# A job that multiplies with the high part of its weights first: the low part moved to the end of the job

## The chip, the cores and the metric

The kernel runs on one core of a Trainium2 chip. The metric is the time of one execution on the device, in microseconds (us); several runs are made and their median counts.

In what follows PE is TensorE, the matrix engine; PEld is its loading of stationary operands; DVE is VectorE; ACT is ScalarE; POOL is GpSimd; SP is the engine that issues most of the DMAs.

## The reference, cut to what matters

Two transformer blocks run one after the other over 512 tokens of width 1024, in float32. The first block has two layers with three kinds of attention and a mixture of 16 experts. The second has four dense gated feed-forward parts (ffn0 to ffn3), a pooling mixer and a dilated attention. What the change touches is the same in all of them, a product of activations with a weight matrix:

```python
h = silu(einsum('nd,edf->enf', xt, w_gate)) * einsum('nd,edf->enf', xt, w_up)   # experts
y = einsum('enf,efd->nd', h * gates, w_down)
f = (silu(h @ w_gate) * (h @ w_up)) @ w_down                                    # dense
u = h @ w_in; q = h @ w_q; k = hk @ w_k; v = hk @ w_v; mix @ w_o                # projections
```

## The kernel before

**Products in three parts.** PE works on a reduced float32 format (fp32r), so each factor is split into a high part, rounded to fp32r, and a low part, the rest. A product is made of three matmuls that accumulate in one PSUM bank: high weight by high activation (L397), high weight by low activation (L398), low weight by high activation (L399). The helper `three` issues them.

**Jobs.** A job makes one output tile of 128 x 512: for each of its K slices of 128 rows (8, in the down products of the dense parts 11, in a few jobs 2 or 4) it issues the three matmuls. Jobs come in pairs, s = 0 and 1; each s has its own slot of weight buffers (`w_stage`, `w_hi`, `w_lo`; RING = 2) and in general its own PSUM bank. There are some 550 jobs.

**Weights.** For each job SP loads a weight tile into `w_stage` once its slot is free. ACT copies it to `w_hi` (L695, `split` on ACT; it waits for the DMA and for `acc_full`, the end of the job that last used the slot) and raises `w_hi_done`. DVE then writes `w_lo` = `w_stage` - `w_hi` (L968) and raises `w_split`, for which SP waits too before it loads the slot's next tile. `begin`, at the head of a job, makes PE wait for `w_split` of its tile and for `acc_free` of its bank.

**Slices that come late.** The activations' high and low parts (`xs_hi`, `xs_lo` from the residual stream, L1326 or L1030; `h_hi`, `h_lo` from the hidden layer, L1184 and L1186) are made slice by slice by ACT and DVE. A job that starts before all of them exist is given `waits`, and then waits before each slice for its count. These are the first job of each layer, of each part (`first_jobs`) and of the pooling's output, and the first job of each group of down products (the down jobs with s = 0 carry the wait too). The last `h_lo` of a group is made by DVE only after the group's last up job has ended: DVE does `w_lo` of the next tile first, then four operations on the hidden tile.

**Other work inside a job.** `first_jobs` passes `before`: in front of the last slice of its first job PE sums the squares for a norm (`norm_sums`, L447), and in front of the fifth slice of its second job it spreads the reciprocal norm over the partitions (`spread`, L464), for which DVE must have computed it. Every engine works its own list in order.

Of the kernel before, what the change touches and what calls it, by code (L numbers as in the profile page):

```python
# [26 lines left out]
RING = 2  # L27
# [21 lines left out]
def build_program(nc, a, out):  # L49
# [4 lines left out]
    with ExitStack() as ctx:  # L54
        cursor = [(nc.sbuf_base + 63) // 64 * 64]

        def sb(name, shape, dt=F32):
            size = int(np.prod(shape[1:])) * 4
            t = nc.alloc_sbuf_tensor_at(name, shape, dt, offset=cursor[0])
            cursor[0] += (size + 31) // 32 * 32  # L60
            assert cursor[0] <= nc.sbuf_usable_end, name
            return t
# [11 lines left out]
        w_hi, w_lo = sb("w_hi", [P, RING, SLOT], F32R), sb("w_lo", [P, RING, SLOT], F32R)  # L74
# [54 lines left out]
        ps = ctx.enter_context(nc.psum_tensor("ps", [P, 8, T], F32))  # L129
# [6 lines left out]
        w_hi_done = sem("w_hi_done")  # L136
        w_split = sem("w_split")
# [256 lines left out]
        def _(pe):  # L394
            def three(o, lh, ll, rh, rl_, start, stop):

                pe.matmul(o, lh, rh, start=start, stop=False)  # L397
                pe.matmul(o, lh, rl_, start=False, stop=False)  # L398
                return pe.matmul(o, ll, rh, start=False, stop=stop)  # L399

            def begin(jp, s, ap, b):
                pe.wait_ge(w_split, 2 * jp + s + 1 + RING)
                pe.wait_ge(acc_free[b], ap + 1)

            def job(jp, s, ap, b, hi, lo, K=KD, M=P, waits=None, before=None):


                begin(jp, s, ap, b)
                for k in range(K):
                    if before is not None:  # L410
                        before(k)
                    if waits is not None:
                        pe.wait_ge(waits[0], waits[1] + k + 1)
                    last = three(ps[0:M, b, :], w_hi[:, s, k * M:k * M + M], w_lo[:, s, k * M:k * M + M],
                                 hi[:, k, :], lo[:, k, :], k == 0, k == K - 1)
                last.then_inc(acc_full, 1)

            def turn(n, b, N, bank):
# [94 lines left out]
            with pe.Fori(0, L) as l:  # L513
                j, c = l * JL, l * AL
                for i in range(4):
                    job(j + i // 2, i % 2, c + i // 2, i % 2, xs_hi, xs_lo, M=64 if i == 3 else P,
                        waits=(xs_ready, l * 16) if i == 0 else None)
                job(j + 2, 0, c + 2, 0, xs_hi, xs_lo)
                job(j + 2, 1, c + 2, 1, xs_hi, xs_lo, M=68)
                pe.wait_ge(const_landed, 144)  # L520
                turn(2 * l, 0, P, 5)
# [9 lines left out]
                for i in range(4):  # L531
                    pe.wait_ge(acc_free[(i + 1) % 2], c + 8 + (i + 1) // 2 + 1)
                    for k in range(2):
                        if i == 0:
                            pe.wait_ge(c_ready, l * 3 + k + 1)
                        m = i * 2 * P + k * P
                        last = three(ps[:, (i + 1) % 2, :], w_hi[:, 1, m:m + P], w_lo[:, 1, m:m + P],
                                     cs_hi[:, k, :], cs_lo[:, k, :], k == 0, k == 1)
# [7 lines left out]
                for i in range(2):  # L546
                    pe.wait_ge(acc_free[(i + 1) % 2], c + 11 + (i + 1) // 2 + 1)
                    for t in (2 * i, 2 * i + 1):
                        last = three(ps[:, (i + 1) % 2, 256 * (t % 2):256 * (t % 2) + 256],
                                     cs_hi[:, 2, t * P:t * P + P], cs_lo[:, 2, t * P:t * P + P],  # L550
                                     w_hi[:, 1, 10 * P:12 * P], w_lo[:, 1, 10 * P:12 * P], True, True)
# [24 lines left out]
                for k in range(KD):  # L576
                    pe.wait_ge(xs_ready, l * 16 + 8 + k + 1)
                    last = three(ps[0:E, 1, :], wr_hi[:, k * E:k * E + E], wr_lo[:, k * E:k * E + E],
                                 xs_hi[:, k, :], xs_lo[:, k, :], k == 0, k == KD - 1)
                last.then_inc(acc_full, 1)  # L580
                hold(pe, logits_copied, l + 1)
                for t in range(NT):
                    last = pe.transpose(ps[:, STAT, t * E:t * E + E], gates_t[:, t * P:t * P + P], ident[0:E, 0:E])
# [10 lines left out]
                for t in range(NT):  # L594
                    last = pe.transpose(ps[0:E, STAT, t * P:t * P + P], rt[:, 0, t * E:t * E + E], ident[:, :])
# [1039 lines left out]
```

## Time and profile before

| | |
|---|---|
| median of 3 runs | 4156.84 us (4155.61 to 4161.99) |
| the profiled execution, span from its first to its last instruction | 4159.4 us |
| PE busy | 3868.9 us, 16340 matmuls |
| DVE busy | 2006.2 us |
| ACT busy | 1267.0 us |
| granted TensorE clock, mean | 0.910 |

The page gives no time of the profiled execution beside its span. In the rows below a time is in us from the start of the span; "[0.85 <-DVE h_lo L1186]" at the end of a row means that the engine was idle for 0.85 us before it and that this instruction of DVE ended the wait. The ends of matmuls are modelled: a matmul is shown as about 0.39 us long while the next one starts after 0.23 us, so the pace is read from the starts. A clock of 1.00 is 2.4 GHz, 0.50 is 1.2 GHz.

### The profile page before, as it was taken

What the parts mean: (1) busy time and instruction counts of PE and PEld (TensorE: products, weight loads), DVE (VectorE), ACT (ScalarE), POOL (GpSimd) and SP (SyncE); (2) the same over time, 40 slices, a digit from 0 to 9 for tenths busy, and PEclk for the clock granted to TensorE, in tenths of its full rate; (3) what the DMA queues carried; (4) which work ended last, traced back from release to release, by engine and by line L of the source; (5) the groups of instructions that cost most, each with busy time, mean ns of one, the idle gap of its engine ahead of it and who ended that gap; (6) DMA issues with size and microseconds to landing.
All of it is one profiled execution on the core that took longest, in us unless ns stands there. A gap on an engine that the chain in (4) does not pass through costs nothing.

```text
span 4159.4 us, 49828 instructions
## 1 busy us (share of the span) xinstructions
PE 3868.9 (93%) x16340; PEld 3011.1 (72%) x16340; DVE 2006.2 (48%) x3440; ACT 1267.0 (30%) x1972; POOL 164.5 (4%) x167
## 2 busy tenths in 40 slices
PE   8888999998899899997999888998999898988998
PEld 6546788886656688886888666887788676766886
DVE  4774433444683444445545455444634444345444
ACT  4543222223543222223222222222322344442221
POOL 0001000001001000001000100001000100000000
PEclk9657999998857899998999898999999899998999
DMA  3001233331100133331223122322323321112322
GB/s 119 25 1 41 92 99 102 103 99 62 58 1 31 64 101 101 105 101 64 91 92 103 59 71 68 99 91 86 112 95 98 110 76 37 55 46 66 98 94 81
DMA packets 86955, 322.17 MB, mean 77 GB/s; under 512 B 11344, under 2 KB 12752, under 8 KB 86192
## 3 DMA queue, kind: packets, MB, share of 16 engines
q1 hardware_dynamic: 82800, 301.95, 22.7%
q0 software_dynamic: 4032, 18.68, 1.4%
q8 instruction: 65, 1.06, 0.1%
q14 instruction: 58, 0.48, 0.0%
HBM read 314.23 MB, written 6.36 MB: 77 GB/s over the span
## 4 chain that ended last, share of the span: by engine, by line
PE 85%; DVE 8%; DVEq 3%; ACT 2%; issue 2%; DMA 0%; ACTq 0%; SPq 0%; POOLq 0%
PE ps L397 24%; PE ps L399 24%; PE ps L398 24%; PE ps L474 4%; PE ps L490 4%; PE ps L480 2%; PE ps L447 1%; DVE w_lo L968 1%; DVE tmp L1338 1%; DVE xs_lo L1326 1%; ACT w_hi L695 1%; PE ps L464 1%; DVEq L1343 1%; DVEq L1031 1%; PE ps L559 1%
## 5 line engine op out<-in xcount | busy, mean ns | idle before, releaser
L968 DVE TENSOR_TENSOR w_lo<-w_stage,w_hi 128x1024 fp32r<-128x1024 f32 (+3 forms) x552 | 694.7, 1259 | 1525.4 <-ACT w_hi L695 1522.5
L397 PE MATMUL ps<-xs_hi,w_hi 128*128 128x512 f32 x3056 | 1229.6, 402 | 119.1 <-DVE xs_lo L1326 75.3
L399 PE MATMUL ps<-xs_hi,w_lo 128*128 128x512 f32 x3056 | 1218.2, 399 | 0.0
L398 PE MATMUL ps<-xs_lo,w_hi 128*128 128x512 f32 x3056 | 1217.5, 398 | 0.0
L695 ACT ACTIVATE w_hi<-w_stage 128x1024 fp32r<-128x1024 f32 (+3 forms) x552 | 597.3, 1082 | 1831.6 <-PE ps L399 1818.4
L397 PEld LDWEIGHTS ps<-xs_hi,w_hi 128*128 128x128 f32 x3056 | 583.5, 191 | 281.0 <-issue 69.0
L399 PEld LDWEIGHTS ps<-xs_hi,w_lo 128*128 128x128 f32 x3056 | 584.4, 191 | 134.6
L398 PEld LDWEIGHTS ps<-xs_lo,w_hi 128*128 128x128 f32 x3056 | 585.8, 192 | 129.4
L397 PE MATMUL ps<-h_hi,w_hi 128*128 128x512 f32 x1216 | 478.4, 393 | 6.8 <-DVE h_lo L1186 6.8
L399 PE MATMUL ps<-h_hi,w_lo 128*128 128x512 f32 x1216 | 477.4, 393 | 0.0
L398 PE MATMUL ps<-h_lo,w_hi 128*128 128x512 f32 x1216 | 476.6, 392 | 0.0
L397 PEld LDWEIGHTS ps<-h_hi,w_hi 128*128 128x128 f32 x1216 | 228.5, 188 | 60.8 <-DVE h_lo L1186 10.2
L399 PEld LDWEIGHTS ps<-h_hi,w_lo 128*128 128x128 f32 x1216 | 228.6, 188 | 51.7
L398 PEld LDWEIGHTS ps<-h_lo,w_hi 128*128 128x128 f32 x1216 | 228.8, 188 | 51.2
L695 ACT ACTIVATE rotated<-ps 32x512 f32<-32x512 f32 (+1 forms) x200 | 118.1, 591 | 60.5 <-PE ps L399 57.8
L1186 DVE TENSOR_TENSOR h_lo<-hidden,h_hi 128x512 f32 (+1 forms) x152 | 105.2, 692 | 21.6 <-issue 4.9
L474 PE MATMUL ps<-heads 64*128 64x128 f32 (+2 forms) x192 | 113.2, 697 | 1.8 <-ACT index_relu L853 1.8
L775 ACT ACTIVATE silu<-tmp 128x512 f32<-128x512 f32 x88 | 55.6, 632 | 192.7 <-DVEq L1161 192.7
L480 PEld LDWEIGHTS ps<-ident,prob 128*128 128x128 f32 x272 | 43.9, 201 | 93.9 <-issue 49.1
L480 PE MATMUL ps<-ident,prob 128*128 128x128 f32 x272 | 86.9, 427 | 19.2 <-DVE prob L1081 19.2
L695 ACT ACTIVATE prob_t<-ps 128x256 f32<-128x256 f32 (+3 forms) x128 | 50.9, 397 | 173.6 <-PE ps L480 173.6
L352 POOL TENSOR_TENSOR sum<-squares 128x512 f32<-128x512 f32 x16 | 22.7, 1422 | 1882.3 <-ACT squares L707 1882.3
(257 smaller groups left out, 3314.5 us busy)
## 6 DMA issues: line engine op xcount, KB each, us to landing
w_stage<-in_f_gu SPq DMA_DIRECT2D x174, 512.0 KB, 3.5
w_stage<-in_w_gu SPq DMA_DIRECT2D x128, 512.0 KB, 3.5
w_stage<-in_f_dn SPq DMA_DIRECT2D x64, 704.0 KB, 4.0
w_stage<-in_w_dn SPq DMA_DIRECT2D x64, 512.0 KB, 3.5
w_stage<-in_w_in SPq DMA_DIRECT2D x28, 512.0 KB, 3.6
w_stage<-in_d_qk SPq DMA_DIRECT2D x24, 512.0 KB, 3.5
w_stage<-in_w_out SPq DMA_DIRECT2D x16, 512.0 KB, 3.5
gate_bcast<-gates_scratch POOLq DMA_DIRECT2D x32, 256.0 KB, 3.3
```

The source lines that it names most:

```text
L397: pe.matmul(o, lh, rh, start=start, stop=False)
L398: pe.matmul(o, lh, rl_, start=False, stop=False)
L399: return pe.matmul(o, ll, rh, start=False, stop=stop)
L447: last = pe.matmul(ps[:, STAT, 0:8], sum2[:, at] if m is None else sq[:, m % 2, at], pick[:, 8 * q:8 * q + 8], start=m is None and q == 0 ...
L464: last = pe.matmul(ps[:, b, q * P:q * P + P], small[:, 4 * i + q:4 * i + q + 1].to_broadcast([P, P]), ident[:, :], start=True, stop=True)
L474: last = pe.matmul(ps[:, b + at // T, at % T:at % T + w], q[i], k, start=True, stop=True)
L480: last = pe.transpose(ps[:, bank + i // 4, (i % 4) * P:(i % 4) * P + P], probs[:, n % ring, i * P:i * P + P], ident[:, :])
L490: last = pe.matmul(o, un["v"][i], probs_t[:, i * P:i * P + P], start=(i == 0), stop=(i == nb - 1))
L695: copy = lambda o, i: nc.scalar.activation(o, i, ACT.Copy)
L775: nc.scalar.activation(sg[:, :], tmp[:, 0, :], ACT.Silu).then_inc(sg_ready, 1)
L968: tt(w_lo[:, s, 0:n], stage[:, s, 0:n], w_hi[:, s, 0:n].bitcast(F32), ALU.subtract).then_inc(w_split, 1)
L1186: tt(hs_lo[:, bass.ds(k, 1), :], h3, hs_hi[:, bass.ds(k, 1), :].bitcast(F32), ALU.subtract).then_inc(h_ready, 1)
```

## The change

`begin` waits for `w_hi_done` of the tile (ACT's copy) in place of `w_split` (DVE's subtraction). For each slice a job now issues the two matmuls with `w_hi`. After the last slice it waits for `w_split`, and then issues the matmuls with `w_lo`, one for each slice, as a run of K at its end. The number of matmuls is the same. The waits for slices and the work in `before` keep their places in the loop over slices, which is now the loop of the high part alone. The tiles for the latent projections and the router's weights, which call `three` outside of `job`, keep the old order.

```diff
             def begin(jp, s, ap, b):
-                pe.wait_ge(w_split, 2 * jp + s + 1 + RING)
+                pe.wait_ge(w_hi_done, 2 * jp + s + 1)
                 pe.wait_ge(acc_free[b], ap + 1)
...
                     if waits is not None:
                         pe.wait_ge(waits[0], waits[1] + k + 1)
-                    last = three(ps[0:M, b, :], w_hi[:, s, k * M:k * M + M], w_lo[:, s, k * M:k * M + M],
-                                 hi[:, k, :], lo[:, k, :], k == 0, k == K - 1)
+                    pe.matmul(ps[0:M, b, :], w_hi[:, s, k * M:k * M + M], hi[:, k, :], start=k == 0, stop=False)
+                    pe.matmul(ps[0:M, b, :], w_hi[:, s, k * M:k * M + M], lo[:, k, :], start=False, stop=False)
+                pe.wait_ge(w_split, 2 * jp + s + 1 + RING)
+                for k in range(K):
+                    last = pe.matmul(ps[0:M, b, :], w_lo[:, s, k * M:k * M + M], hi[:, k, :], start=False, stop=k == K - 1)
                 last.then_inc(acc_full, 1)
```

## Rows read from the trace of the kernel before

**Rows 1.** The page: the last chain's shares by engine; ACT's copies into w_hi.

```profile
PE 85%; DVE 8%; DVEq 3%; ACT 2%; issue 2%; DMA 0%; ACTq 0%; SPq 0%; POOLq 0%
...
L695 ACT ACTIVATE w_hi<-w_stage 128x1024 fp32r<-128x1024 f32 (+3 forms) x552 | 597.3, 1082 | 1831.6 <-PE ps L399 1818.4
```

**Rows 2.** PE's waits by releaser: total us, times, longest us.

```profile
PE ps L397 <- DVE xs_lo L1326: 75.3, 31, 17.8
...
PE ps L397 <- DVE w_lo L968: 20.0, 4, 10.5
...
PE ps L397 <- DVE h_lo L1186: 6.8, 8, 0.8
```

**Rows 3.** Timeline (start, us, engine line op): first matmuls of three consecutive expert jobs.

```profile
463.53 0.40 PE L397 MATMUL ps<-xs_hi,w_hi 128*128 128x512 f32 x1
...
469.12 0.39 PE L397 MATMUL ps<-xs_hi,w_hi 128*128 128x512 f32 x1
...
474.58 0.40 PE L397 MATMUL ps<-xs_hi,w_hi 128*128 128x512 f32 x1
```

**Rows 4.** Timeline: first down job of an expert group; the other seven alike.

```profile
513.31 0.40 PE L397 MATMUL ps<-h_hi,w_hi 128*128 128x512 f32 x1
...
518.47 0.69 DVE L1186 TENSOR_TENSOR h_lo<-hidden,h_hi 128x512 f32 x1
519.22 0.50 PE L397 MATMUL ps<-h_hi,w_hi 128*128 128x512 f32 x1 [0.85 <-DVE h_lo L1186]
```

**Rows 5.** Timeline: first down job of ffn0, its last slice, the next job.

```profile
2096.55 0.40 PE L397 MATMUL ps<-h_hi,w_hi 128*128 128x512 f32 x1
...
2102.04 0.69 DVE L1186 TENSOR_TENSOR h_lo<-hidden,h_hi 128x512 fp32r<-128x512 f32 x1
...
2104.25 0.40 PE L397 MATMUL ps<-h_hi,w_hi 128*128 128x512 f32 x1
```

**Rows 6.** Timeline: first job of ffn1 from slice 4 on, and its third job.

```profile
2523.45 0.80 PE L397 MATMUL ps<-xs_hi,w_hi 128*128 128x512 f32 x1 [1.47 <-DVE xs_lo L1326]
...
2524.10 2.43 DVE L1326 SCALAR_TENSOR_TENSOR xs_lo<-x,ngain,xs_hi 128x512 fp32r<-128x512 f32 x3
...
2527.62 0.99 PE L447 MATMUL ps<-pick,sum 128*128 128x8 f32 x8
...
2539.43 0.50 PE L397 MATMUL ps<-xs_hi,w_hi 128*128 128x512 f32 x1 [0.19 <-DVE tmp L1160]
```

**Rows 7.** Timeline: PE's wait before the third job of the dilated attention.

```profile
3339.86 0.57 PE L397 MATMUL ps<-xs_hi,w_hi 128*128 128x512 f32 x1 [2.35 <-DVE tmp L1038]
3340.24 0.63 PE L398 MATMUL ps<-xs_lo,w_hi 128*128 128x512 f32 x1
...
3343.22 0.52 PE L399 MATMUL ps<-xs_hi,w_lo 128*128 128x512 f32 x1
```

**Rows 8.** Timeline: first job of the pooling's output, and its last slice.

```profile
2454.26 0.47 PE L397 MATMUL ps<-xs_hi,w_hi 128*128 128x512 f32 x1 [2.39 <-issue]
...
2457.97 0.69 DVE L1472 TENSOR_TENSOR xs_lo<-tmp,xs_hi 128x512 fp32r<-128x512 f32 x1 [0.81 <-ACT xs_hi L695]
```

**Rows 9.** Timeline: the first job of the program.

```profile
7.97 1.04 ACT L695 ACTIVATE w_hi<-w_stage 128x1024 fp32r<-128x1024 f32 x1
...
10.52 0.79 PE L397 MATMUL ps<-xs_hi,w_hi 128*128 128x512 f32 x1 [10.52 <-DVE w_lo L968]
```

**Rows 10.** Timeline: the third expert job, behind the router.

```profile
430.90 1.06 ACT L695 ACTIVATE w_hi<-w_stage 128x1024 fp32r<-128x1024 f32 x1
...
433.37 0.79 PE L397 MATMUL ps<-xs_hi,w_hi 128*128 128x512 f32 x1 [4.39 <-DVE w_lo L968]
```

**Rows 11.** Timeline: the third job of the second layer.

```profile
998.45 0.49 PE L397 MATMUL ps<-xs_hi,w_hi 128*128 128x512 f32 x1 [0.71 <-DVE w_lo L968]
```

**Rows 12.** Two stretches: length, busy us (instructions) by engine, PEclk, DMA share, GB/s.

```profile
3340.10:3343.50 3.40, 3.40 (x9) 2.62 (x9) 3.31 (x5) 0.91 (x2) 0.00 (x0) 0.50 0.98 389
...
2456.10:2459.40 3.30, 3.30 (x17) 2.70 (x16) 1.66 (x3) 0.63 (x1) 0.00 (x0) 1.00 0.51 151
```

## The prediction

> **What bounds the kernel now.** I read the shares of the chain of waits on the page first: TensorE (PE) holds 85% of it, so only what delays or feeds PE counts [rows 1]. Next, PE's waits by releaser, to see what w_lo costs today. Over the whole span PE was held by w_lo four times, 20.0 us in total; by a slice of xs_lo from L1326 31 times, 75.3 us; and by a slice of h_lo eight times, 6.8 us [rows 2]. In the other 546 of some 550 jobs the low part is there before PE asks, so the new wait can free nothing in them. (The page counts 552 copies into w_hi, one a job but for the two latent tiles [rows 1].) Then the timeline, for the pace inside a job and for the places where a job starts before all its slices exist.
>
> A steady job is 24 matmuls back to back: 5.59 us in one slot, 5.46 us in the other, so 0.2329 and 0.2275 us each [rows 3]. Both hold the same three lines, eight times each, so the order of the lines inside a job doesn't set the pace; I price the permutation at nothing.
>
> Where slices are still being made, the interleaved order is a cover: PE does three matmuls for each slice it has, and they fill the time until the next one comes. The change keeps two for each slice and puts the third behind the last slice. Twenty-five jobs start like that: 8 first down jobs of the expert blocks, 8 of the dense blocks, 6 first jobs of a stage, 2 layer starts, and the first job of the pool's output. The question is what stands in front of the last slice.
>
> **Expert down jobs (8).** The job starts at 513.31 and PE has used up seven slices (21 matmuls) when h_lo of the last one ends at 518.47 + 0.69 = 519.16; PE waits 0.85 us and goes on at 519.22 [rows 4]. That slice hangs on DVE behind the up job before, which doesn't move. With the change PE has 14 matmuls to do, 14 x 0.2329 = 3.3 us, and waits 5.9 - 3.3 - the last matmul's tail = about 2.5 us. After the slice it has 2 + 8 matmuls left and not 3. Loss: 7 x 0.2329 = 1.63 us, eight times 13.0 us. Behind PE nothing absorbs it: the next wait of PE on this path is in the same place a quarter later.
> The Trainium skill ("TensorE: Matmul & The Clock Gate", section "Wait — 56ns, not 53.3ns?") gives 215.7 ns for a warm matmul of 512 columns; by that the eight tails would be 12.1 us, an estimate. The trace's 0.2275 to 0.2329 decides.
>
> **Dense down jobs (8).** Eleven slices. The job runs 33 matmuls in 2104.25 - 2096.55 = 7.70 us without a wait: PE reaches the last slice after 30 of them, 7.00 us in, and h_lo of it ended at 2102.04 + 0.69 = 2102.73, 6.18 us in [rows 5]. The cover has 0.8 us to spare today. With 20 matmuls ahead PE is there after 20 x 0.2333 = 4.67 us and goes on at 6.24, 1.57 us later (some 1.4 as the profile counts a wait, from the end of the matmul before). Then come 13 matmuls and the slower restart (the matmul that goes on after the expert job's wait is 0.1 us longer than the others [rows 4]): 6.24 + 0.1 + 13 x 0.2329 = 9.37, against 7.70. Loss 1.67, eight times 13.3 us.
>
> **First jobs of a stage (6).** Here the slices come from the residual loop, at half clock. In ffn1 PE starts slice 4 at 2523.45 and, three matmuls a slice, is through with slice 6 at 2527.62, where the sums of squares begin; slices 5 to 7 of xs_lo are made by 2524.10 + 2.43 = 2526.53 [rows 6]. With two a slice PE is through with slice 6 at about 2527.0, 0.65 us earlier. Behind the sums it has seven matmuls more than before: 1.63 us at full clock. And 0.19 us of a wait behind the second job goes, since PE comes later to it [rows 6]. 1.63 - 0.65 - 0.19 = 0.8 us each for ffn1, ffn2 and ffn3; 1.2 for ffn0, whose lead I put at one matmul. In dilated, the third job waits 2.35 us for DVE [rows 7]; that swallows the tail, and in pool DVE sets the pace too. I leave 0.2 and 0.3 there. Sum 4.1 us. Bounds: 1.6 (0.4 in four stages), and 12 if all the tails run at half clock (3343.22 - 3340.24 over seven, 0.426 us a matmul, [rows 7]: 7 x 0.426 - 0.84 = 2.1 in four stages, plus the clock of the sums).
>
> **Pool output (1).** The job starts at 2454.26; xs_lo of its last slice ends at 2457.97 + 0.69 = 2458.66 [rows 8]. Before, PE needs it after 21 matmuls, at about 2459.1: no wait. After 14 matmuls it is there at 2457.6 and waits: 7 x 0.23 - 0.42 + 0.1 = 1.3 us lost; bounds 0 and 1.6.
>
> **What is gained.** At the start w_hi ends at 7.97 + 1.04 = 9.01 and PE starts at 10.52 [rows 9]; it would start some 1.26 us earlier, 0.25 us behind w_hi as now behind w_lo. It works at half clock there, so 1.26 us are three matmuls, worth 0.7 later on: 0.7 to 1.26, I take 1.0. Behind the router, in both layers: w_hi ends at 431.96, PE starts at 433.37 behind w_lo [rows 10]: 0.7 to 1.26 each, and up to 1.6 more if the shorter pause spares the half clock that follows; I take 1.0 each, 2.0. At the second layer's start the tail (1.63 - 0.65) meets a wait of 0.71 us on w_lo, which goes, as it is shorter than DVE's operation [rows 11]: 0.3 lost, bounds -0.7 and 0.9. The sum of these gains can't be the 20.0 us of [rows 2]: of each such wait only DVE's one operation is skipped; ACT's copy and the DMA stay.
>
> **One wait more in each job.** ACT's split still waits for acc_full, so no buffer comes free sooner. Behind the new wait stand the job's low matmuls and all later jobs; in a steady job DVE's w_lo is done before the job starts, so it is passed. Its price: a job with eleven passed waits ran at 0.2333 [rows 5], jobs without at 0.2329 and 0.2275 [rows 3]. So between nothing and 33 x 0.0058 / 11 = 0.017 us a wait, 550 times 0 to 9.6 us. I take 0: 0.2333 is all but the slower of the two paces that jobs without such waits have.
>
> **The clock in the new stalls.** After one wait of 2.35 us the matmuls ran at 0.426 us, granted clock 0.50 (1.2 GHz), for eight matmuls: 8 x (0.426 - 0.23) = 1.6 us [rows 7, 12]. After another of 2.39 us it stayed at 1.00 (2.4 GHz) [rows 8, 12]. The new stall of 2.5 us is of that kind. I take one fall in the eight, 1.6 us; bounds 0 and 12.8.
>
> **Sum.** 13.0 + 13.3 + 4.1 + 1.3 + 0.3 + 1.6 - 1.0 - 2.0 = 30.6 us. The profiled span is 4159.4, 2.6 above the median of the runs (4156.84; 4155.61 to 4161.99); the page shows no time around the span. On the median: 4187.
>
> **Rivals.** (1) Not slower: the last slice is in time anyway. It decides at h_lo 3.3 us into the expert job and 4.7 into the dense one; [rows 4, 5] show 5.85 and 6.18, and the chain before it isn't touched. Then 26.3 and 1.6 go: 4159. Chance 0.07. (2) The clock falls at every expert stall: 30.6 + 7 x 1.6 = 41.8, so 4199; at the dense ones too, 4212. For it the 2.35 us wait, against it the 2.39 us one. Chance 0.10. By the Trainium skill (same page, section "Why this matters for your kernels") only idle gaps longer than any of these stalls should cost the clock, and then none would fall; the 2.35 us wait of this trace says otherwise. (3) The wait in mid-job is not free, or the row of low matmuls takes the slower pace in every job (half of 550 x 8 x 0.0054 = 12 us): 4197 to 4199. Against it [rows 3, 5]. Chance 0.06. (4) The starts win the whole 20.0 us of w_lo and not 3.0: 4170. Against it what precedes w_lo [rows 9, 10]. Chance 0.05. The forecast keeps 0.72.
>
> **The numbers.** Low end: 26.3 + 1.6 - 0.7 - 1.3 - 5.7 = 20, less 2 for the runs' spread: 4175, and rival 4 mostly outside. High end: 26.3 + 12 + 1.6 + 0.9 + 6 (half the clock's bound) - 2.1 = 45, so 4201, which takes in most of rivals 2 and 3. 0.2% is 8.3 us, about what a measurement can tell from no change. Faster 0.03 (rival 1 with every gain at its end), same 0.05, slower 0.92.
>
> **What would show it.** In the profile after: PE's waits on h_lo rise from eight to sixteen, about 2.5 us in the expert and 1.4 us in the dense blocks, some 31 us in all; the four waits on w_lo are gone or shorter; L399's matmuls stand in rows of eight or eleven; steady jobs keep 5.46 and 5.59 us. It is wrong if no wait on h_lo appears in the dense blocks, if steady jobs change length, or if PE waits for w_lo in mid-job.

## The result, and the profile after

The changed kernel takes 4208.1 us (median of 4 runs, 4207.9 to 4210.37), against 4156.51 us for the kernel before beside it (4 runs, 4155.61 to 4161.99): slower, ratio 1.0118, 95% interval 1.0104 to 1.0133, so +51.6 us where +30.6 was forecast. The sign and the places were right; the size was not, and 4208 lies above the range's end of 4201.

The spans of the two profiled executions are 4159.4 and 4206.2 us, 46.8 apart; the other 4.8 of the 51.6 are where these executions stand. A run's time is 1.7 us above its span where both are on record (after: 4207.9 and 4206.2), so after's profiled execution stands at its median, and before's some 4.6 us above its own. In the later rounds the kernel before had medians of 4159.6 to 4160.9 us over 70 runs; against these the loss would be 47 to 48.5 us, as in the traces. What follows splits the 46.8.

The page of the kernel after, its span, the shares of the chain of waits, and ACT's copies into w_hi (now L698; the lines behind the edit are three higher than before):

```profile
span 4206.2 us, 50276 instructions
...
PE 84%; DVE 8%; DVEq 3%; ACT 2%; issue 2%; ACTq 0%; DMA 0%; POOLq 0%
...
L698 ACT ACTIVATE w_hi<-w_stage 128x1024 fp32r<-128x1024 f32 (+3 forms) x552 | 597.3, 1082 | 1883.8 <-PE ps L418 1868.9
```

TensorE (PE) still holds the chain, as in [rows 1]. PE's waits by releaser (total us, times, longest us), which answer to [rows 2]:

```profile
PE ps L414 <- DVE xs_lo L1329: 85.2, 36, 17.8
...
PE ps L414 <- DVE h_lo L1189: 31.0, 16, 2.5
...
PE ps L414 <- DVE xs_lo L1201: 9.4, 1, 9.4
...
PE ps L414 <- ACTq L782: 7.1, 2, 3.6
```

The view has no wait on w_lo any more. In its place stand 9.4 us for the first activations and 7.1 us behind the routers: 16.5 of the 20.0 us stay. The waits on h_lo went from 8 to 16 and from 6.8 to 31.0 us.

A steady expert job, from the timeline (start, us), against [rows 3]: the first matmuls of three jobs, and the row of eight low ones.

```profile
461.52 0.41 PE L414 MATMUL ps<-xs_hi,w_hi 128*128 128x512 f32 x1
...
465.25 2.02 PE L418 MATMUL ps<-xs_hi,w_lo 128*128 128x512 f32 x8
467.11 0.39 PE L414 MATMUL ps<-xs_hi,w_hi 128*128 128x512 f32 x1
...
472.56 0.41 PE L414 MATMUL ps<-xs_hi,w_hi 128*128 128x512 f32 x1
```

5.59 and 5.45 us, as before. The first down job of an expert group, two of the eight, from the wait on the last slice to the start of the next job, against [rows 4]:

```profile
517.20 0.50 PE L414 MATMUL ps<-h_hi,w_hi 128*128 128x512 f32 x1 [2.47 <-DVE h_lo L1189]
517.54 0.39 PE L415 MATMUL ps<-h_lo,w_hi 128*128 128x512 f32 x1
517.77 2.02 PE L418 MATMUL ps<-h_hi,w_lo 128*128 128x512 f32 x8
519.62 0.39 PE L414 MATMUL ps<-h_hi,w_hi 128*128 128x512 f32 x1
...
652.48 0.80 PE L414 MATMUL ps<-h_hi,w_hi 128*128 128x512 f32 x1 [2.48 <-DVE h_lo L1189]
653.07 0.63 PE L415 MATMUL ps<-h_lo,w_hi 128*128 128x512 f32 x1
653.50 2.99 PE L418 MATMUL ps<-h_hi,w_lo 128*128 128x512 f32 x8
656.32 0.39 PE L414 MATMUL ps<-h_hi,w_hi 128*128 128x512 f32 x1
```

The waits are the same length, yet the ten matmuls behind them take 519.62 - 517.20 = 2.42 us in the one and 656.32 - 652.48 = 3.84 us in the other. The windows of these two stretches show why (busy us of PE, PEld, DVE, ACT and POOL with counts, then the granted clock, DMA share, GB/s):

```profile
652.48:655.90 3.42, 3.42 (x9) 2.71 (x10) 0.00 (x0) 0.00 (x0) 0.00 (x0) 0.54 0.32 77
517.20:520.61 3.41, 3.41 (x15) 2.82 (x16) 0.00 (x0) 0.79 (x1) 0.00 (x0) 1.00 0.23 77
```

Half clock (1.2 GHz) against full (2.4 GHz). Five of the eight expert stalls are followed by half clock, those at 652, 789, 926, 1636 and 1772 us; those at 517, 1500 and 1909 us are not.

The first down job of ffn0, against [rows 5]: a wait of 1.40 us where there was none, and none of the eight dense stalls is followed by half clock.

```profile
2125.90 0.69 DVE L1189 TENSOR_TENSOR h_lo<-hidden,h_hi 128x512 fp32r<-128x512 f32 x1
...
2126.64 0.50 PE L414 MATMUL ps<-h_hi,w_hi 128*128 128x512 f32 x1 [1.40 <-DVE h_lo L1189]
```

The first job of ffn1, against [rows 6]. PE now waits for a slice that it used to find ready (0.22 us at 2554.49), and the sums of squares (L450) run at half clock, 0.21 us a matmul, where they began at 2527.62 in [rows 6] and took 0.11:

```profile
2554.49 0.79 PE L414 MATMUL ps<-xs_hi,w_hi 128*128 128x512 f32 x1 [0.22 <-DVE xs_lo L1329]
...
2556.36 1.71 PE L450 MATMUL ps<-pick,sum 128*128 128x8 f32 x8
2557.92 3.56 PE L450 MATMUL ps<-pick,squares 128*128 128x8 f32 x16
2561.33 0.78 PE L414 MATMUL ps<-xs_hi,w_hi 128*128 128x512 f32 x1
```

The third job of the dilated attention waits 1.41 us where it waited 2.35 [rows 7]; the pool's output waits 1.00 us for its last slice [rows 8]; behind the router PE waits 3.56 us, not 4.39 [rows 10], and is now released by L782, ACT's release of the PSUM bank; the program's first matmul comes 1.16 us earlier than in [rows 9]:

```profile
3383.23 0.47 PE L414 MATMUL ps<-xs_hi,w_hi 128*128 128x512 f32 x1 [1.41 <-DVE tmp L1041]
...
2487.02 0.50 PE L414 MATMUL ps<-xs_hi,w_hi 128*128 128x512 f32 x1 [1.00 <-DVE xs_lo L1475]
...
430.96 0.79 PE L414 MATMUL ps<-xs_hi,w_hi 128*128 128x512 f32 x1 [3.56 <-ACTq L782]
...
9.36 0.79 PE L414 MATMUL ps<-xs_hi,w_hi 128*128 128x512 f32 x1 [9.36 <-DVE xs_lo L1201]
```

The largest single surprise is the start of ffn0. The windows from the first slice's arrival to the last matmul of the third job, first of the kernel before, then of the kernel after:

```profile
1963.82:1991.31 27.49, 24.77 (x103) 18.89 (x104) 16.55 (x26) 11.45 (x17) 7.91 (x7) 0.86 0.13 39
```

```profile
1983.09:2015.17 32.08, 29.46 (x103) 22.40 (x104) 16.74 (x27) 11.55 (x17) 7.87 (x7) 0.68 0.14 37
```

The same 103 matmuls keep PE busy for 4.69 us longer, at a mean clock of 0.68 and not 0.86. Some of this is the chance of one execution: in five further traces whose first job of ffn0 keeps the order of before (e1, e2, e3, e5 and e8 below) the same stretch takes 25.9 to 29.1 us, at 0.78 to 0.91. The 32.08 us lie outside that.

To place all of the 46.8 us I compared, job by job, when the last matmul of each of the 568 accumulations starts in two traces. Where the difference grows, time was lost. The table holds the growth in us, relative to the trace of before, for the kernel after and for the experiments below:

```
                        forecast  after    e2    e3    e4    e5    e6    e7    e8    e9
start and first router     -2.0   -2.0   -0.8   0.3  -1.7  -1.0  -1.2  -3.1  -6.5  -3.1
expert groups (8)          14.6   19.7   25.5   0.0  -0.1  13.0  -0.1  -0.1  -8.7  13.2
dense groups (8)           13.3   13.3    0.0  13.3   0.0   0.0   0.1   0.1   0.0  13.3
first jobs, ffn0            1.2    6.4    0.8   1.4   5.2  -1.8  -0.2   3.1   0.1   2.4
first jobs, other 5 stages  2.9    7.5    0.0  -2.2   7.6  -7.0   4.2  -3.7   0.0   1.1
pool's output               1.3    1.4    0.0   1.4   1.7   0.1   1.7   1.6  -0.1   1.3
all other                  -0.7    0.5    0.6   3.3   0.7  -2.8   2.5   3.4   2.1  -0.4
sum                        30.6   46.8   26.2  17.5  13.4   0.5   7.0   1.4 -13.1  27.7
```

(The forecast's 1.6 us for the clock stands with the expert groups, its second router with "all other".) A start that an experiment's edit doesn't touch still moves by up to 3 us from one execution to the next, the five together by up to 7.0 (e5), and "all other" by up to 3.4; the rows of the expert and the dense groups don't move. Each column is one execution: e3's was the slowest of its twelve and e5's the fastest, so their sums of 17.5 and 0.5 stand beside +13.7 and +10.1 by the medians. Of ffn0's 6.4 us in after, 1.8 lie in front of the first slice's arrival.

### The profile page after: what moved, and what is told of

The parts are those of the page before. It is cut to its first block, busy times and chain, and to the rows that moved or that the text cites. A ratio compares the mean times of both kernels' runs of the same rounds, so it can differ in the third digit from the quotient of the medians.

```text
span 4206.2 us, 50276 instructions
## 1 busy us (share of the span) xinstructions
PE 3884.5 (92%) x16340; PEld 3023.6 (72%) x16340; DVE 2006.6 (48%) x3440; ACT 1266.8 (30%) x1972; POOL 164.2 (4%) x167
## 4 chain that ended last, share of the span: by engine, by line
PE 84%; DVE 8%; DVEq 3%; ACT 2%; issue 2%; ACTq 0%; DMA 0%; POOLq 0%
PE ps L418 24%; PE ps L414 23%; PE ps L415 23%; PE ps L477 4%; PE ps L493 4%; PE ps L483 2%; PE ps L450 1%; ACT w_hi L698 1%; DVE w_lo L971 1%; DVE tmp L1341 1%; DVE xs_lo L1329 1%; DVEq L1346 1%; PE ps L467 1%; DVEq L1034 1%; PE ps L562 1%
## 5 line engine op out<-in xcount | busy, mean ns | idle before, releaser
L698 ACT ACTIVATE w_hi<-w_stage 128x1024 fp32r<-128x1024 f32 (+3 forms) x552 | 597.3, 1082 | 1883.8 <-PE ps L418 1868.9
L418 PE MATMUL ps<-xs_hi,w_lo 128*128 128x512 f32 x3056 | 774.6, 396 | 0.0
L418 PE MATMUL ps<-h_hi,w_lo 128*128 128x512 f32 x1216 | 304.9, 397 | 0.0
L698 ACT ACTIVATE rotated<-ps 32x512 f32<-32x512 f32 (+1 forms) x200 | 118.0, 590 | 60.5 <-PE ps L418 57.8
L698 ACT ACTIVATE prob_t<-ps 128x256 f32<-128x256 f32 (+3 forms) x128 | 50.8, 397 | 173.7 <-PE ps L483 173.7
```

The lines of the kernel that those rows point to most:

```text
L418: last = pe.matmul(ps[0:M, b, :], w_lo[:, s, k * M:k * M + M], hi[:, k, :], start=False, stop=k == K - 1)
L698: copy = lambda o, i: nc.scalar.activation(o, i, ACT.Copy)
```

## The experiments

Each was timed in five rounds beside the kernel before, whose median there was 4159.87 (e1 to e4), 4159.63 (e5 to e8) and 4160.85 us (e9 to e11). The ratios come with their intervals; the us are differences of medians. None leaves work out; where matmuls are added, their products are overwritten or not read.

**e1: the change without the 25 jobs that wait for slices.**

```diff
...
+                tail = waits is None
+                begin(jp, s, ap, b, w_hi_done if tail else w_split)
+                if tail:
+                    ...the order of the change...
+                    return
                 ...the order of before...
```

> The whole change (start on w_hi, wait for w_lo in mid-job, row of low matmuls at the end), but only in the some 525 jobs that don't wait for slices; the 25 jobs with waits keep the interleaved order and start on w_lo. Theory A (all of the loss comes from the 25 jobs: cover lost in front of the last slice, and TensorE's clock falling in the longer stalls): 0 to 1.5 us faster than before, from the two starts behind the router (0.5 us each in the trace of after), so about 4155.5. Theory B (the wait in mid-job or the row of low matmuls costs something in every job): 10 to 20 us slower than before, 4167 to 4177.

Ratio 1.0003 (0.9994 to 1.0012), +2.4 us. PE's waits on h_lo are those of before:

```profile
PE ps L397 <- DVE h_lo L1200: 6.7, 8, 0.8
```

The new wait and the row of low matmuls in 525 jobs cost nothing that can be measured, at most 5 us by the interval. Theory B falls.

**e2, e3, e4: only the new order, only in some of the 25 jobs** (all start on w_lo, as before).

```diff
+                tail = waits is not None and K == KD and hi is hs_hi   # e2: expert down jobs
+                tail = waits is not None and K == GK                   # e3: dense down jobs
+                tail = waits is not None and hi is xs_hi               # e4: stage and layer starts
```

> Low matmuls last only in the down jobs with waits of the eight expert groups; all else as before, and these jobs too start on w_lo. Theory A (lost cover and the clock): eight tails of 1.63 us, 13.0, and about 1.5 us for each stall behind which the clock is halved; in the trace of after that was five of eight, 7.5 us. 20.5 us slower, 4177; between 13 (no fall) and 25 (eight falls). Theory B (a cost in every job): 32 jobs instead of 550, so the 13.0 at most and little on top, 4170 or less. Theory C (the clock in the whole-program trace falls for another reason than these stalls): 13 us, with no half clock behind the stalls.

Ratio 1.0063 (1.0046 to 1.008), +27.4 us. The timeline shows one stall, with the row of low matmuls and the next job:

```profile
929.05 0.73 PE L416 MATMUL ps<-h_hi,w_hi 128*128 128x512 f32 x1 [2.47 <-DVE h_lo L1199]
929.57 0.63 PE L417 MATMUL ps<-h_lo,w_hi 128*128 128x512 f32 x1
930.00 3.19 PE L419 MATMUL ps<-h_hi,w_lo 128*128 128x512 f32 x8
933.03 0.39 PE L397 MATMUL ps<-h_hi,w_hi 128*128 128x512 f32 x1
```

Here all eight stalls are followed by half clock, which sets in within the first seven matmuls of the restart and slows about eight. The groups cost 25.5 us in the profile: 13.0 for the tails (the seven low matmuls of each job that moved behind its last slice) and 12.5 for the clock. The expectation had taken five falls from the trace of after; the 27.4 us lie at theory A's upper bound of 25, which the interval (19 to 33) takes in.

> Low matmuls last only in the down jobs with waits of the eight dense groups; all else as before. Theory A: eight times 1.67 us, 13.3 us slower, 4170, eight waits on h_lo of 1.4 us that are new, no half clock behind them. Theory B: less than that, as 13 of the 51 us would belong to other jobs; the waits of 1.4 us would have to be hidden somewhere, 4157 to 4165.

Ratio 1.0033 (1.0023 to 1.0043), +13.7 us; in the profile the dense groups cost 13.3, and PE's new waits are

```profile
PE ps L416 <- DVE h_lo L1199: 11.2, 8, 1.4
```

As theory A has it, with no half clock behind them. This trace shows something else, at the first job of the pool's output, which e3 leaves as it was. The wait in front of it is the one of [rows 8], which kept the full clock; here half clock follows it:

```profile
2460.48 0.77 PE L397 MATMUL ps<-xs_hi,w_hi 128*128 128x512 f32 x1 [2.39 <-issue]
```

```profile
2460.48:2463.42 2.94, 2.94 (x7) 2.37 (x8) 2.65 (x3) 0.80 (x2) 0.00 (x0) 0.50 0.32 125
```

In the same stretch the trace of before has 13 matmuls, at 1.00. This wait stands in all thirteen traces with 2.38 to 2.40 us; half clock followed it in five (e1, e3, e4, e6, e7) and not in eight. The 1.4 us of the table's row for the pool's output in e3, and the 1.6 in e7, are this clock; in after and e9 the clock stayed, and their 1.4 and 1.3 are the tail.

> Low matmuls last only in the first jobs of the six stages, of the two layers and of the pool's output (nine jobs); all else as before, start on w_lo. Theory A (lost cover, and half clock for longer since PE idles between the slices): the prediction had 5.7 us for these; the trace of after shows ffn0 8.0 less 3.3 for its down groups, ffn1 3.7, pool with its output 2.3, dilated 2.7, ffn2 and ffn3 0.2 and 0.7, so 12 to 16 us slower, 4169 to 4173, with longer stretches of half clock at these stage starts. Theory D (these starts cost what was predicted, and the rest is spread elsewhere): 5.7 us, 4162.

Ratio 1.004 (1.0026 to 1.0054), +16.9 us: theory A (12 to 16), not D (5.7). ffn0's start costs 5.2 us in this profile. Its window, over the same work as the two above:

```profile
1962.20:1994.88 32.68, 29.85 (x103) 22.42 (x104) 16.49 (x26) 11.42 (x17) 7.87 (x7) 0.68 0.12 34
```

The clock of 0.68 is that of after: it comes with the order of these jobs alone. The losses of e2 to e4 add up to 27.4 + 13.7 + 16.9 = 58.0, against 51.6 for the whole change with its early starts: within the intervals, the 25 jobs hold all of it.

**e5: e2 with useless work in the stall.**

```diff
...
+                for k in range(fill):      # 9 in the first down job of an expert group
+                    pe.matmul(ps[0:M, b, :], w_hi[:, s, 0:M], hi[:, 0, :], start=True, stop=True)
```

> The kernel with low matmuls last in the expert down jobs alone (26 us slower than before, half clock behind all eight stalls), and in front of the first down job of each of the eight groups nine useless matmuls whose product the job then overwrites: 72 matmuls of 0.23 us, 16.6 us of work. The last slice comes when it came, so they lie in the stall, which shrinks from 2.47 to about 0.4 us. Theory A (the half clock follows from PE standing idle): no half clock behind these waits, 8 x 1.6 = 13 us faster than without them, so 13 us slower than before, 4173. Rival (the clock there falls for the row of low matmuls or by chance, not for the idle time): 26 us slower than before still, 4186.

Ratio 1.0027 (1.0016 to 1.0038), +10.1 us instead of +27.4: 72 matmuls more, and 17 us less. The same group as in e2's rows:

```profile
918.25 2.26 PE L412 MATMUL ps<-h_hi,w_hi 128*128 128x512 f32 x9
...
924.16 0.50 PE L419 MATMUL ps<-h_hi,w_hi 128*128 128x512 f32 x1 [0.38 <-DVE h_lo L1205]
924.50 0.40 PE L420 MATMUL ps<-h_lo,w_hi 128*128 128x512 f32 x1
924.73 2.02 PE L422 MATMUL ps<-h_hi,w_lo 128*128 128x512 f32 x8
```

The row of eight takes 2.02 us and not 3.19; none of the eight waits of 0.38 us is followed by half clock. The groups cost 12.99 us: the eight tails, which the prediction had worked out as 13.0. So the half clock behind the stalls followed from PE standing idle, not from the row of low matmuls.

**e6: e4 with useless work between the slices.**

```diff
...
                         pe.matmul(..., w_hi[:, s, ...], lo[:, k, :], ...)
+                        if before is not None and k < K - 1:
+                            pe.matmul(ps[0:M, 5, :], w_hi[:, s, k * M:k * M + M], hi[:, k, :], start=True, stop=True)
```

> The kernel with low matmuls last in the nine jobs at stage and layer starts alone (about 17 us slower than before), and in the six first jobs of a stage one useless matmul into an unused PSUM bank behind the pair of each of the first seven slices, 42 in all. PE then does three matmuls a slice again while slices come, and the row of low ones is still behind the last slice. Theory A (in ffn0 and ffn1 the loss is mostly half clock that follows from the idle time between slices): ffn0's start costs about 1.6 us instead of 5.2, ffn1's 1.6 instead of 3.5, the others as they were or 0.7 more for the lead that goes: 9 to 12 us slower than before in all, 4169 to 4172. Rival (it is the tail alone, in whatever clock): 17 us or more, 4177.

Ratio 1.0021 (1.001 to 1.0032), +8.3 us instead of +16.9; the interval overlaps a little with that of e4. ffn0's start is back at before's length, with seven more matmuls in it:

```profile
1965.19:1992.75 27.56, 24.89 (x110) 19.17 (x111) 16.55 (x26) 11.46 (x17) 7.91 (x7) 0.92 0.15 41
```

The clock is 0.92 in place of 0.68. It is also above before's 0.86, which hides the tail: that is still there. So in this execution keeping PE busy took the clock's share of ffn0's loss away; e9 has less of it. At the other five stages the table's rows (4.2 against 7.6) point the same way, but lie within what untouched starts vary by, so there it is not shown stage by stage.

**e7: the change, with the cover kept in front of the last slice.**

```diff
...
                 for k in range(K):
+                    if waits is not None and k == K - 1:
+                        pe.wait_ge(w_split, 2 * jp + s + 1 + RING)
+                        ...the low matmuls of slices 0 to K - 2...
```

> The whole change, but in the 25 jobs with waits the low matmuls of all slices except the last are put in front of the last slice's wait. Theory A: the expert groups are back at waits of 0.85 us at full clock and the dense groups at none, so both cost nothing; at the stage starts the tail is gone but PE still idles between the slices, so some of the half clock stays, 2 to 8 us in all; the starts behind w_hi give 1.4 at the program's start and 0.5 behind each router. In all 0 to 6 us slower than before, 4159 to 4165. Rival (the stage starts lose by the tail alone): 2 us faster than before. Theory B (a wait or a row in every job costs): excluded by the run with the ungated jobs, and here it would be 10 us or more.

Ratio 1.0006 (0.9997 to 1.0015), +2.3 us. Expert and dense groups are at -0.1 and 0.1 us; ffn0's start still costs 3.1, as PE still idles between its slices (30.4 us from the first slice on, at a clock of 0.71). That is theory A; the rival's gain of 2 us lies outside the interval (-1.2 to +6.2).

**e8: the other way round, more cover than before.**

```diff
                 begin(jp, s, ap, b)                      # waits for w_hi_done
                 ...high by high, high by low of slice 0...
+                if k == 0:
+                    pe.wait_ge(w_split, 2 * jp + s + 1 + RING)
                 ...low by high; slices 1 to K - 1 in the order of before...
+            def two_jobs(jp, ap, waits, ahead=2):        # first two down jobs of an expert group
+                ...slices 0 to 6 of job s = 0; slices 0 and 1 of job s = 1...
+                pe.wait_ge(waits[0], waits[1] + KD)
+                ...slice 7 of job s = 0; slices 2 to 7 of job s = 1...
```

> The kernel before (interleaved order) with two edits: every job starts on w_hi and waits for w_lo behind its first two matmuls; and in each of the eight expert groups the first down job, once it has done seven slices, does two slices of the second down job before it waits for its last slice. By theory A more cover must give back what less cover lost: eight waits of 0.85 us and the slower restart go, 7.6 us; the starts give 1.4 and twice 0.5 us: 10 us faster than before, ratio 0.9976. Rival (PE's waits there are not on the path that sets the end; the next wait takes them up): 0 to 2.4 us faster, 0.9994 or more.

Ratio 0.9977 (0.9967 to 0.9987), 4149.22 us against 4159.63: faster than both kernels; 0.9976 was expected. The view of waits has no row for h_lo left, and the expert groups give 8.7 us, 1.1 each. The part of the change that gained (the start on w_hi) is kept; its order is reversed.

**e9: the whole change with the useless work of e5 and e6.**

```diff
+                for k in range(fill): ...                        # as e5
+                    if before is not None and waits is not None and k < K - 1: ...   # as e6
```

> The whole change in all 550 jobs, plus the useless matmuls of the two runs before: nine in front of the first down job of each expert group (72), and one behind the pair of each of the first seven slices in the six first jobs of a stage (42). Theory A (the change costs its lost tails, and what it cost beyond them is half clock that follows from PE standing idle): the tails remain, 13 for the experts, 13.5 for the dense groups, about 8 for the stage starts, less about 2.5 for the early starts: 30 to 34 us slower than before, 4190 to 4194, against 51.6 for the change without the useless work. Rival (the half clock isn't the difference): 50 us or more slower, 4210.

Ratio 1.0068 (1.0055 to 1.0081), +27.3 us where the bare change has +51.6. With 114 useless matmuls the change costs 24 us less, and what is left is close to the prediction's sum without its clock term (30.6 - 1.6 = 29.0), somewhat under the 30 to 34 expected; expert and dense groups stand at 13.2 and 13.3 in the profile. ffn0's start, with the same useless work as in e6, is less well off than there:

```profile
1972.37:2002.65 30.28, 28.00 (x110) 22.00 (x111) 16.78 (x27) 11.56 (x17) 7.91 (x7) 0.80 0.15 41
```

The clock is 0.80, between after's 0.68 and e6's 0.92. Most of after's loss there follows the clock, then, but what the useless work gives back differs from one execution to the next.

**e10, e11: e8 with useless work in the waits at the stage starts.**

```diff
+            def warm(n, w, x):
+                for _ in range(n):
+                    pe.matmul(ps[:, 5, :], w, x, start=True, stop=True)
                 ...in a stage's first job, in front of slice k...
+                    if stage is not None:                # e11; e10: 38, 13, 1, 2 for 70, 24, 2, 4
+                        warm((70 if stage == 'ffn0' else 24) if k == 0 else (2 if stage == 'ffn0' else 4) if k <= 4 else 0, ...)
                 ...e11 alone, in front of the spread of the norm at a stage's end...
+                warm(12, xs_hi[:, 0, 0:P], xs_hi[:, 1, :])
```

> The faster kernel (start on w_hi, interleaved order, two slices of the second down job ahead in the expert groups), and in the six first jobs of a stage useless matmuls into an unused PSUM bank while PE waits: in front of the first slice 13 (ffn0 38), which at half clock fill the wait of 6.0 us (17.8), and two (ffn0 one) behind each of the next four waits. Theory A (half clock follows idle time): the half clock at these starts ends sooner, and what PE does behind the last slice (sums, the second job) runs at full clock: 1 to 4 us a stage, 5 to 20 us faster than that kernel, 0.993 to 0.9965 of before. Rival (the slices set the pace there, and PE's clock only turns work into waiting): no change, 0.9977. Against both, a matmul too many delays a slice by 0.2 to 0.4 us.

Ratio 0.9964 (0.9951 to 0.9976), 13.7 us faster than before. Against e8's 0.9977 (0.9967 to 0.9987) the intervals overlap: a further gain is likely, and not shown.

> As the run before, but with enough useless matmuls to fill the waits at full clock: 12 in each wait of 3.0 to 3.9 us for the norm's result at a stage's end, 24 (ffn0 70) in front of the first slice, four (ffn0 two) in front of each of the next four. Theory A: the clock never falls there, 10 to 25 us faster than the faster kernel, 0.992 to 0.995 of before. If it falls nevertheless, the useless work takes twice the time and delays the slices: 24 x 0.427 = 10.2 us in a wait of 6.0, up to 4 us a stage slower, 1.003 of before.

Ratio 0.9948 (0.993 to 0.9966), 4135.09 us against 4160.85: the lowest median of all. Its interval lies just outside e8's and overlaps with e10's. The stage start of ffn1, from the end of the stage before to the last matmul of the third job, first in e8, then in e11:

```profile
2488.15:2531.66 43.51, 29.81 (x113) 22.21 (x113) 29.84 (x56) 13.85 (x20) 7.77 (x5) 0.69 0.11 32
```

```profile
2480.49:2521.40 40.91, 36.05 (x163) 27.88 (x164) 29.92 (x57) 13.88 (x20) 7.84 (x5) 0.97 0.11 33
```

Fifty matmuls more, a clock of 0.97 in place of 0.69, and the stretch is 2.6 us shorter.

## Why the prediction fell short, step by step

- **The expert tails, 13.0 us:** right. e5 takes the clock away and shows 12.99; the waits of 2.47 us in after are the 2.5 foretold.
- **The dense tails, 13.3:** right, 13.3 in three profiles, waits of 1.40 us.
- **The clock in the new stalls, "one fall in the eight, 1.6 us":** this step failed. There were five falls in the profile of after (19.7 - 13.0 = 6.7 us) and eight in e2 (12.5 us). The two waits of [rows 7, 8] were one for, one against, and I put the eight stalls on the side of the one against; "bounds 0 and 12.8" held the answer. The one against was chance: the same wait, at the same place, was followed by half clock in five of thirteen traces (e3). Rival (2), every expert stall, which had a chance of 0.10, is what e2 shows; after lies halfway to it. 13 of the 16 waits of 2.47 us in after and e2 were followed by half clock. By the Trainium skill ("TensorE: Matmul & The Clock Gate", section "Why this matters for your kernels") only idle gaps longer than these should cost the clock; the traces show otherwise.
- **First jobs of a stage, "Sum 4.1 us":** this step failed too, 13.9 us in after. The tail and the lead were counted right, but at the clock that the trace of before shows at each stage. Two matmuls a slice in place of three leave PE idle more between slices, and the half clock stays longer: at ffn0, priced at 1.2 us, 6.4 were lost, 4.6 of them behind the first slice, at a clock of 0.68 where the traces with the order of before have 0.78 to 0.91. With the useless work of e9 the six starts cost 3.5 us. That the loss at the other five (7.5, and 7.6 in e4) is clock as well is likely and not shown stage by stage.
- **Pool's output, 1.3:** right. After and e9, where the clock stays full, wait 1.00 us there and lose 1.4 and 1.3.
- **The starts:** the row has -2.0 us, as forecast, but e4, e5 and e6, whose jobs start on w_lo, have -1.0 to -1.7 in it, so the row doesn't show the gain. The waits do: the first matmul comes 1.16 us earlier (1.26 foretold). Behind the router the wait shrank by 0.83 us and not by DVE's 1.23, because the bank's release by ACT comes last there now.
- **The wait in mid-job and the permuted order, priced at nothing:** right, by e1. The ground given for the order was none: both slots of [rows 3] have the same order, so they can't tell what another one costs.
- **The sum:** 51.6 measured; with PE kept busy in these waits, 27.3 (e9), against 29.0 forecast without the clock. Of the 21 us that the prediction lacked, the traces place 16.2: 5.1 in the expert groups, 9.8 in the first jobs, 1.3 elsewhere. The other 4.8 are where the four runs of the kernel before stand against its trace. The prediction had the clock in two places, 1.6 us in the sum and a bound ("12 if all the tails run at half clock"). The range's high end added 12 for the first jobs and 6 for the stalls, 45 in all; the traces have 13.9 and 6.7, and 46.8 in all. So the middle was short by the clock for the most part (shown in the expert groups and at ffn0). Of the 7 us between the range's end and the 51.6, these terms hold 2; the other 4.8 are the kernel before's four runs again.

What stays open: why three of the eight expert stalls in after kept the full clock. Their waits are as long as the others, 2.47 to 2.48 us, and the work in front of them is alike, at full clock. The wait of [rows 8] shows the same from trace to trace.

## What to carry to other kernels

An order that does three small things with each arriving piece is a cover; before moving one of the three behind the last piece, count what stands in front of that piece's arrival. Price the idle time that appears twice: once for itself, and once for the matmuls behind it at half clock, which doubled the bill in e2 (13.0 to 25.5 us in the expert groups). Better than the move was the reverse, work of the next job pulled ahead into the wait (e8).

## What the runs showed of the hardware

Work that nobody needs can pay: 72 useless matmuls made e2 17 us faster, and those of e11 take e8 from 0.9977 to 0.9948 of before. Half clock followed waits of 2.47 us in 13 of 16 cases; it followed none of the 24 waits of 1.40 us (after, e3, e9) and none of the 16 of 0.38 us (e5, e9). Equal waits in one program differ in it, and one and the same wait of 2.39 us differs from trace to trace (5 of 13), so a single wait in a trace, for or against, is no forecast.
